# The end of the second experts: a pair ahead of the last triple, downs by column halves, norm rows spread by products

**Trace summary.** How to read it: one execution, slowest core, us unless ns; L and a number is a source line. 1 busy time by engine, 2 the same in 40 slices (tenths; PEclk the granted TensorE clock), 3 DMA queues, 4 the chain that set the end, 5 groups by cost and what they waited for, 6 DMA issues and landing times.

```text
span 1256.7 us, 19932 instructions
## 1 busy us (share of the span) xinstructions
PE 1098.0 (87%) x8894; PEld 618.8 (49%) x8894; DVE 410.5 (33%) x820; ACT 205.4 (16%) x433; POOL 125.9 (10%) x148
## 2 busy tenths in 40 slices
PE   8989999987666766766899999999999999999896
PEld 6744546442222222222364546888878665455342
DVE  5247645111000100100126976653267351110103
ACT  3121433000000000000000002311232032222111
POOL 0000000010000796000003640000000000000000
PEclk8999999999888888888899999999999999999998
DMA  8523648999999999999993475320345769999993
GB/s 301 184 79 135 267 201 363 428 427 427 427 429 425 427 428 428 426 429 426 429 384 111 140 206 207 134 69 14 128 175 226 289 253 398 425 427 424 425 422 124
DMA packets 59623, 379.11 MB, mean 302 GB/s; under 512 B 5775, under 2 KB 9231, under 8 KB 37775
## 3 DMA queue, kind: packets, MB, share of 16 engines
q1 hardware_dynamic: 58048, 370.69, 72.8%
q10 hardware_dynamic: 1486, 7.09, 1.7%
HBM read 375.15 MB, written 1.05 MB: 299 GB/s over the span
## 4 chain that ended last, share of the span: by engine, by line
PE 63%; DMA 30%; DVE 3%; ACT 2%; issue 1%; SPq 0%; DVEq 0%; ACTq 0%
DMA arena<-in_w_expert_up 20%; PE psum L505 12%; PE psum L508 10%; PE psum L1482 4%; PE psum L3022 4%; PE psum L875 4%; PE psum L2424 3%; DMA arena<-in_w_expert_gate 3%; DMA arena<-in_expert_w_in 3%; DMA arena<-in_expert_w_down 2%; PE psum L1515 2%; PE psum L3046 2%; PE psum L2671 2%; PE psum L2520 2%; PE psum L1126 2%; DMA arena<-in_w_expert_down 2%
## 5 line engine op out<-in xcount | busy, mean ns | idle before, releaser
L1482 PE MATMUL psum<-arena 128*32 128x256 f32 x2048 | 145.0, 432 | 88.1 <-DMA arena<-in_w_expert_up 53.9
L505 PE MATMUL psum<-arena 128*128 128x512 f32 x352 | 157.4, 598 | 3.2 <-ACT arena L542 1.6
L1482 PEld LDWEIGHTS psum<-arena 128*32 128x32 f32 x2048 | 69.5, 121 | 164.3 <-DMA arena<-in_w_expert_up 68.3
L1515 PE MATMUL psum<-arena 128*32 128x512 f32 x480 | 117.9, 644 | 15.5 <-DMA arena<-in_w_expert_down 11.1
L508 PE MATMUL psum<-arena 128*128 128x256 f32 x544 | 123.2, 382 | 1.0 <-ACT arena L1963 1.0
L508 PEld LDWEIGHTS psum<-arena 128*128 128x128 f32 x544 | 101.4, 189 | 18.0 <-issue 2.6
L505 PEld LDWEIGHTS psum<-arena 128*128 128x128 f32 x352 | 64.8, 190 | 81.7 <-issue 81.4
L3022 PE MATMUL psum<-arena 128*32 (+2 forms) x608 | 72.3, 605 | 7.8 <-DMA arena<-in_expert_w_in 6.2
L1515 PEld LDWEIGHTS psum<-arena 128*32 128x32 f32 x480 | 29.9, 117 | 92.0 <-issue 66.6
L1551 DVE TENSOR_TENSOR arena<-arena,psum 128x256 f32<-128x256 f32 x16 | 6.8, 422 | 208.3 <-ACT arena L1532 208.3
L1661 POOL TENSOR_TENSOR arena<-arena 128x16 f32<-128x16 f32 (+6 forms) x64 | 43.7, 682 | 153.5 <-DMA arena<-in_ssm_bc 148.6
(11 more groups left out here) (500 smaller groups left out, 1268.9 us busy)
## 6 DMA issues: line engine op xcount, KB each, us to landing
arena<-in_w_expert_gate SPq DMA_DIRECT2D x32, 2048.0 KB, 25.5
arena<-in_w_expert_up SPq DMA_DIRECT2D x32, 2048.0 KB, 26.3
arena<-in_w_expert_down SPq DMA_DIRECT2D x31, 2048.0 KB, 24.1
arena<-in_expert_w_in SPq DMA_DIRECT2D x28, 2048.0 KB, 19.6
arena<-in_w_in SPq DMA_DIRECT2D x19, 2048.0 KB, 8.2
arena<-in_expert_w_down SPq DMA_DIRECT2D x32, 1024.0 KB, 16.6
arena<-in_w_out SPq DMA_DIRECT2D x4, 2048.0 KB, 8.1
arena<-in_expert_w_in SPq DMA_DIRECT2D x8, 1024.0 KB, 10.7
```

Of the source, the lines that this page charges most:

```text
L505: mm = pe.matmul(o, lhs[:, k, sub * P:(sub + 1) * P], w[:, k, :], start=(k == 0), stop=(k == kt - 1))
L1482: mm = pe.matmul(ps[32 * c:32 * c + 32], xin[:, e, k], w[:, j, 256 * n:256 * n + 256], start=(k == 0), stop=(k == KD - 1))
L1515: mm = pe.matmul(y_ps[at:at + 32, 512 * n:512 * n + 512], hid_T4[:, j, half], w[:, j, 512 * n:512 * n + 512], start=(half == 0 and j == 0) ...
```

**Timings so far.**

| what | value |
|---|---|
| median of 3 runs | 1257.16 us (1254.67 to 1259.21) |
| profiled execution, span | 1256.7 us |
| TensorE busy (matmul) | 1098.0 us, 87% |
| VectorE, ScalarE, GpSimd busy | 410.5, 205.4, 125.9 us |
| read from HBM | 375.15 MB, 299 GB/s over the span |
| chain that ended last | TensorE 63%, DMA 30%, VectorE 3%, ScalarE 2% |

**Computes.**

```python
x = layer_norm(DEEPNORM_ALPHA * x + h, ln1_w[l], ln1_b[l])
h = hier_moe(x, router_group_w[l], ..., expert_w_gate[l], expert_w_up[l], expert_w_down[l])
x = layer_norm(DEEPNORM_ALPHA * x + h, ln2_w[l], ln2_b[l])

# hier_moe: 32 experts of inner width 256, two per token, each weighted
hid = silu(xb @ expert_w_gate[e]) * (xb @ expert_w_up[e])
y   = hid @ expert_w_down[e]

# layer_norm
y = (x - mean) * rsqrt(var + LN_EPS) * w + b
```

**Change tried.** The pair's turn runs ahead of the last triple's. Gates and ups of these two turns are loaded and multiplied separately. The last triple's downs are loaded, multiplied, copied and added by column halves of 512. The norm's rows come in as four pieces of 512 numbers on one partition each and are spread to 128 partitions by products with ones, copied out of `y_ps` by ScalarE. Statistics are taken per half; the last quarter of the output is scaled by ScalarE and then multiplied and shifted by GpSimd.

```diff
+W2_SLOT = [e % W2_SLOTS for e in range(3 * TRIPLES - 3)] + [0, 1, 2] + [3, 4]
...
+            turn_number = lambda u: u if u < LAST - 1 else 2 * LAST - 1 - u
...
+            def load_row_parts(sp):
+                for j, (n, c) in enumerate((("ln2_w", 0), ("ln2_w", 512), ("ln2_b", 0), ("ln2_b", 512))):
+                    src = bass.AP(tensor=D["rows"].tensor, offset=row_at[n][0] + c, ap=[[0, 1], [1, 512]])
+                    sp.dma_start(row_parts[32 * j:32 * j + 1], src).then_inc(inc("l2_parts_loaded"), 16)
...
# transfers
-                    for u in (LAST - 2, LAST - 1):
-                        ins(u)
-                    outs(LAST - 2)
-                    ins(LAST)
-                    outs(LAST - 1)
-                    outs(LAST)
-                    sp.wait_ge(*count("m2_in", LAST))
-                    load_last_ln_rows(sp)
+                    load_row_parts(sp)
+                    ins(LAST - 2, LAST - 3)
+                    ins_by_halves(LAST, ("m2_in", LAST - 2), ("m2_in", LAST - 2), "m2_gates_loaded0")
+                    outs(LAST - 2, LAST - 3)
+                    outs(LAST, LAST - 2)
+                    ins_by_halves(LAST - 1, ("m2_in", LAST - 1), ("m2_in", LAST - 1), "m2_gates_loaded1")
+                    sp.wait_ge(*count("m2_down", LAST - 1))
+                    for n in range(2):
+                        for e in experts_of(LAST - 1):
+                            load_half_down(sp, W2_SLOT[e], e, n)
...
# TensorE, new helpers
+                    def gates_of(u):
+                        pe.wait_ge(*count("m2_tokens", 2 * nth(u)))
+                        pe.wait_ge(*count(f"m2_gates_loaded{LAST - u}", 16 * len(experts_of(u))))
+                        half_products_in(tokens_of(u), groups[u], 0)
+                    def ups_of(u):
+                        in_loaded(u)
+                        half_products_in(tokens_of(u), groups[u], 1).then_inc(inc("m2_in"), 1)
+                    def spread_rows(name):
+                        j = 2 * ("ln2_w", "ln2_b").index(name)
+                        for h in range(2):
+                            r = slice(32 * (j + h), 32 * (j + h) + 1)
+                            mm = pe.matmul(y_ps[:, 512 * h:512 * h + 512], routing2.v[r], row_parts[r], start=True, stop=True)
+                        mm.then_inc(inc("l2_spread"), 1)
+                    def last_half(u, n):
+                        pe.wait_ge(*count(f"m2_half_loaded{n}", 16 * len(experts_of(u))))
+                        half_products_down(turned[turn_number(u) % 2], [downs(w) for w in groups[u]], n).then_inc(inc("m2_half_down"), 1)
+                    def add_half(u, n):
+                        pe.wait_ge(*count(f"m2_half{n}", 1))
+                        for t in range(NT):
+                            pe.matmul(bank(2 * t + n), turned[turn_number(u) % 2][:, (2 + t) * P:(3 + t) * P],
+                                      y_sb[:, 512 * n:512 * (n + 1)], start=False, stop=True).then_inc(inc("m2_combined"), 1)
...
# TensorE, order of the last turns
-                    groups[LAST - 1] = weights_of(LAST - 1)
-                    into(LAST - 1)
-                    out_of(LAST - 2, nth(LAST - 1))
-                    turn_of(LAST - 1)
-                    add(LAST - 2)
-                    groups[LAST] = weights_of(LAST)
-                    into(LAST)
-                    out_of(LAST - 1, None)
-                    turn_of(LAST)
-                    add(LAST - 1)
-                    out_of(LAST, None)
-                    add(LAST)
+                    for u in (LAST, LAST - 1):
+                        groups[u] = weights_of(u)
+                    pe.wait_ge(*count("l2_parts_loaded", 64))
+                    pe.wait_ge(*count("m2_tokens", 2 * nth(LAST - 1)))
+                    spread_rows("ln2_w")
+                    gates_of(LAST)
+                    ups_of(LAST)
+                    pe.wait_ge(*count("l2_row", 2))
+                    spread_rows("ln2_b")
+                    pe.wait_ge(*count("l2_row", 4))
+                    out_of(LAST - 2, None)
+                    turn_of(LAST)
+                    add(LAST - 2)
+                    gates_of(LAST - 1)
+                    out_of(LAST, None)
+                    ups_of(LAST - 1)
+                    add(LAST)
+                    turn_of(LAST - 1)
+                    pe.wait_ge(*count("m2_turned_out", LAST + 1))
+                    last_half(LAST - 1, 0)
+                    add_half(LAST - 1, 0)
+                    last_half(LAST - 1, 1)
+                    add_half(LAST - 1, 1)
...
# ScalarE
+                    def take_rows(j):
+                        act.wait_ge(*count("l2_spread", j + 1))
+                        for h in range(2):
+                            act.activation(ln_rows[("ln2_w", "ln2_b")[j]][:, 512 * h:512 * h + 512], y_ps[:, 512 * h:512 * h + 512],
+                                           ACT.Copy).then_inc(inc("l2_row"), 1)
...
# the last norm
+                act.wait_ge(*count("l2_shift", 1))
+                act.activation(x_sb[:, 1, 512:1024], bank(3), ACT.Identity, scale=self.rs[:, 1:2], bias=self.shift)\
+                   .then_inc(inc("l2_normal"), 1)
+            def gpsimd(self, pool):
+                c = slice(512, 1024)
+                pool.wait_ge(*count("l2_normal", 1))
+                pool.tensor_tensor(x_sb[:, 1, c], x_sb[:, 1, c], ln_rows["ln2_w"][:, c], ALU.mult).then_inc(inc("l2_weighted"), 1)
+                pool.wait_ge(*count("l2_weighted", 1))
+                pool.tensor_tensor(x_sb[:, 1, c], x_sb[:, 1, c], ln_rows["ln2_b"][:, c], ALU.add).then_inc(inc("l2_last_out"), 1)
...
-                    for n in range(2):
+                    if t == 1:
+                        dve.scalar_tensor_tensor(self.shift, self.mean_var[1][:, 0:1], -1.0, self.rs[:, 1:2], ALU.mult, ALU.mult)\
+                           .then_inc(inc("l2_shift"), 1)
+                    for n in range(2 - t):
...
-                for t in range(NT):
-                    dve.wait_ge(*count("m2_combined", t + 1))
-                    finish.statistics(dve, t)
+                for n in range(2):
+                    for t in range(NT):
+                        dve.wait_ge(*count("m2_combined", 2 * n + t + 1))
+                        last = finish.half_statistics(dve, t, n)
+                        if n:
+                            step(last)
+                            finish.variance(dve, t)
```

More of the change, by code:

```diff
@@ L81, in shape_constants @@
     put("triple_numbers", np.broadcast_to(c % HALF_ROOM + 1 + HALF_ROOM * (c // HALF_ROOM == 0), (P, 4 * HALF_ROOM)))
-    w2_at = np.array([W2_AT[e % W2_SLOTS] for e in range(3 * TRIPLES)]).reshape(TRIPLES, 3)
+    w2_at = np.array([W2_AT[W2_SLOT[e]] for e in range(3 * TRIPLES)]).reshape(TRIPLES, 3)
     put("w2_first", np.broadcast_to(w2_at[:, 0], (P, TRIPLES)))
@@ L2812, in rows @@
                 dve.tensor_scalar(residual, ident, DEEPNORM_ALPHA, None, ALU.mult).then_inc(inc("r2_rows"), 1)
-            return Stage(tensor=tensor, vector=vector, scalar=scalar, parts=(None, rows, None))
+            return Stage(tensor=tensor, vector=vector, scalar=scalar, v=ones, parts=(None, rows, None))
         routing2 = route2()
@@ L2825, in __init__, with half_statistics, variance @@
                 self.mean_var = [tiny(2) for t in range(NT)]
-                self.ms, self.sd, self.rs, self.unread = tiny(NT), tiny(NT), tiny(NT), tiny(1)
-            def statistics(self, dve, t):
+                self.ms, self.sd, self.rs, self.unread, self.shift = tiny(NT), tiny(NT), tiny(NT), tiny(1), tiny(1)
+            def half_statistics(self, dve, t, n):
+                return dve.bn_stats(self.parts[t][:, 6 * n:6 * n + 6], bank(2 * t + n))
+            def variance(self, dve, t):
                 step = vchain(dve)
-                for n in range(2):
-                    last = dve.bn_stats(self.parts[t][:, 6 * n:6 * n + 6], bank(2 * t + n))
-                step(last)
                 step(dve.bn_aggr(self.mean_var[t], self.parts[t]))
@@ L2886, in experts2, with load_in, down_loads @@
             picked_of = lambda u: pair_picked if u == LAST else picked[u % 2]
-            def load_in(sp, s, e, parts=(0, 1)):
+            row_parts = x_words[:, KD * P + 2 * NT * P:KD * P + 2 * NT * P + 512]
+            def load_row_parts(sp):
+                for j, (n, c) in enumerate((("ln2_w", 0), ("ln2_w", 512), ("ln2_b", 0), ("ln2_b", 512))):
+                    src = bass.AP(tensor=D["rows"].tensor, offset=row_at[n][0] + c, ap=[[0, 1], [1, 512]])
+                    sp.dma_start(row_parts[32 * j:32 * j + 1], src).then_inc(inc("l2_parts_loaded"), 16)
+            def load_in(sp, s, e, parts=(0, 1), sem=None):
                 words = slice(2048 * parts[0], 2048 * parts[-1] + 2048)
                 src = D["expert_w_in_2"][bass.ds(e, 1)].rearrange("o p n -> (o p) n")
-                sp.dma_start(w2[s][:, words], src[:, words]).then_inc(inc(f"m2_in_loaded{s}"), 16)
```

(113 more changed lines are left out.)

53 lines of the change are left out of this document (23 added, 30 removed), and 5 rows, old and new, of the table SHARED.

**Estimate beforehand.** It took TensorE, not transfers, to bound the kernel from 1206.3 us on. Last combine 6.8 us later, tail 2.4 us back: +4.4, cut to +3.8 for possible overlap, giving 1261.0 us, range 1256.0 to 1264.5.

**Outcome.** The edit hardly moved the run time (+0.36%).

The kernel after the change took 1259.95 us (median of 14 runs, 1256.30 to 1265.76); the kernel before, on the same chip, 1255.84 us (14 runs, 1253.57 to 1259.21). The ratio is 1.0036, with a 95% interval of 1.0025 to 1.0046: slower by about 4 us.

What follows compares the result with a forecast made beforehand.

Steps and rivals of the forecast that it cites:

- the ground of the forecast: From 1206.3 us on TensorE bounds the kernel, not transfers; removed or reordered transfers free at most 1.65 us.
- The spread products' size: On TensorE, four products spreading the norm rows cost about 3.7 us if run one after the other.
- one of the two conditions: Strongest way to not slower: spread products overlap in pairs, 1.8 us less; within 0.3% had 0.40, faster 0.14.
- The wait for the copies: Ahead of turn 8's downs, TensorE waits for two ScalarE copies of the second norm row, estimated at 1.4 us.
- The start of the last combine: On TensorE, the last half combine starts near 1249.4 instead of 1242.62, 6.8 us later.
- the last triple's turning, its copy and the wait between column halves: At the end of the new order, these cost about 2.2 us that was hidden or absent before.
- one half combine more: Ahead of the last combine on TensorE, one half combine comes first, costing 1.85 us.
- the waits for transfers: Before the last combine TensorE waits for transfers twice, 1.18 and 0.47 us; the change frees at most 1.65 us.
- The tail: From the last combine's start to the end: about 11.7 us instead of 14.1, so 2.4 us back.
- the statistics: In the tail, taking statistics by halves saves about two of 0.65 us each.
- a small saving: In the tail, moving one half's scaling (1.5 us) to ScalarE and GpSimd saves little; two GpSimd passes follow.
- the other condition: Second part of the strongest way to not slower: two short GpSimd passes, about 0.6 us less, ending at 1259.0.

**Why the forecast of a slower kernel was right.**

**The main cause.** The norm's rows are spread by products on TensorE, in a stretch where TensorE is the engine that everything waits for. On the chain of work that ended last the four products took 1.13 + 1.08 us, and the following downs waited 1.24 us more for ScalarE to copy the second row out of the banks that they write: 3.45 us. The whole stretch, from the in-products of turn 8 (the last that both kernels do alike) to the end of the execution, grew by 70.2 - 66.8 = 3.5 us. With the rows brought by two late transfers again, and all else of the change kept, the stretch was 66.7 us and the kernel took 1256.4 us against 1255.9 us before the change (ratio 1.0007, 0.9996 to 1.0018): the loss is gone.

**TensorE sets this stretch, not the transfers.** This was the ground of the forecast, and it held. Before the change TensorE waited for transfers from turn 9 on only 1.18 and 0.47 us. With the spread products put alone into the old order, those two waits vanished, and the stretch grew by 1.8 us (the 1.57 us taken off that a lower clock cost in that execution) instead of 3.45. The row transfers that the change removes were issued at 1217.3 us, behind the last weights in the queue, and had landed by 1234.9; no engine sat idle for them, and VectorE first uses the rows at 1248.2. They delayed nothing.

**The spread products' size was off.** The forecast counted four products one after the other, 3.7 us, from the 0.93 us that one such product takes in a combine. They took 2.21: the two of a pair, whose single rows lie on different partitions (0 and 32, 64 and 96), ran largely at once, 1.13 us for two. That is what the Trainium skill says in "TensorE: Matmul & The Clock Gate", section "Why this matters for your kernels": products of small contraction on different groups of 32 partitions run side by side. The trace agrees, with 1.13 us for two against 1.98 us for the two full products of a half combine. This overlap was one of the two conditions that the forecast named for a kernel that is not slower; it held, 1.5 us of the 1.8 us set for it, and the kernel was slower all the same. The wait for the copies had been put at 1.4 us and was 1.24.

**The start of the last combine came later by 5.3 us; the forecast had 6.8.** From the end of the wait for the last triple's tokens to the last combine it took 1242.62 - 1206.34 = 36.28 us before and 1243.25 - 1201.68 = 41.57 us after. The terms that the forecast names are 3.7 us for the products, 1.4 for the wait for the copies, 2.2 for the last triple's turning, its copy and the wait between column halves, and 1.85 for one half combine more, less 1.65 for the waits for transfers. They add up to 7.5, not 6.8, and the forecast does not say where the rest went. Against these terms the products were 1.5 us smaller, and turning, copy and wait came to about 1.4 in place of 2.2 (0.5 us more from the turning to the last downs, 0.9 us more in these downs and the waits behind them).

**The tail came back by 1.8 us; the forecast had 2.4.** From the last combine to the end it took 14.1 us before and 12.25 after. The first statistics start 0.86 us sooner after the combine's start (forecast 0.9), and the statistics are 1.3 us shorter (forecast 1.3). From the first scaling to the end it takes 0.3 us longer (8.8 against 8.5 us), where a small saving had been expected: GpSimd's two passes took 1.10 and 1.09 us and ended last. They were the other condition for a kernel that is not slower, and they were not short.

**How much of the number is luck.** The difference forecast was 3.8 us, the medians differ by 4.1 and the stretches by 3.5. The start of the last combine was forecast 1.5 us too late and the tail's gain 0.55 us too large, so two errors partly cancel, and 0.6 us had been taken off for overlapping products. That the forecast comes so near is in part luck; that TensorE's work sets the stretch is not. The 1261.0 us were counted from 1257.16 us, the median of the first three runs of the kernel before, which is 1.3 us above that of the 14.

**The parts add up.** With the new order of turns and the new tail, but whole downs and rows by transfers, the kernel took 1252.5 us against 1255.9 (ratio 0.9975), and the stretch 64.0 us, 2.8 less than before: no wait for transfers, and the pair's in-products start while the last triple's tokens are still being copied. Spreading rows into the same banks ahead of the pair holds TensorE back for those tokens (1.7 us); column halves of the last downs cost 1.1 us (69.2 us with whole downs, 70.2 with halves); products and copies cost 3.45. The sum, 64.0 + 1.7 + 1.1 + 3.45 = 70.25, is the stretch of the changed kernel. The forecast saw only the balance: it did not say that the new order by itself gains.

**What stays open.** The medians differ by 4.1 us and the stretches by 3.5. The rest may be the lower clock described below, which the profiled execution of the changed kernel did not have in this stretch. This is not shown: the mean granted clocks of the timed runs (0.947 to 0.960 for the changed kernel, 0.947 to 0.962 in 28 runs of the kernel before) overlap. The price of the halves rests on traces: four runs with whole downs and the spread products took 1263.0 us though their profiled stretch was 1.07 us shorter than that of the changed kernel, and nothing here explains it.

**What to carry to other kernels.**

Work taken off a queue that nobody waits for, and put on the engine that everybody waits for, costs its time and the waits behind it, less what that engine's own waits absorb: two late transfers of rows were free, and the products in their place cost 3.45 us where no wait was left to fill, 1.8 us in the old order with its two waits for transfers. A change made of several parts is best measured in parts, since a gain of 2.8 us was hidden here under 6.2 us of losses. Where whole spans vary by more than the effect, count from an event that both kernels share.

**What was not expected of the hardware.**

The granted clock fell behind spread products in three of the five executions profiled with them: turn 8's downs took 5.21 us against 3.64 for the last triple's, with the spread alone, at a granted clock of 0.50 from 1214 to 1216.5 us; and the pair's gates took 5.36 us against 3.67 for the ups in two kernels with the second spread between gates and ups, at a mean granted clock of 0.83 from 1205 to 1215 us. TensorE had idled 1.69 us, and then run the single-row products for 1.13 us, just ahead of those gates. In the kernel before, with the same wait of 1.68 us followed by full in-products, in the changed kernel with the rows by transfers and in the new order alone, the granted clock was 1.00 there, in one profiled execution each. Each fall cost 1.6 to 1.7 us. That the products of one row bring it about was not tried apart from the rest, and in two executions with the same wait and the same products, that of the changed kernel among them, the clock did not fall.

A fall does not need such products. In all eight profiled executions the in-products of turn 7 or of turn 8 took 8.6 to 8.8 us in place of 7.07, behind a wait of 2.7 to 3.8 us for weights, as here in the kernel before:

```profile
1167.81 8.77 PE L3022 MATMUL psum<-arena 128*32 x64 [2.92 <-DMA arena<-in_expert_w_in]
```

```profile
1168.00:1172.00 4.00, 4.00 (x24) 1.03 (x20) 0.00 (x0) 0.00 (x0) 0.00 (x0) 0.57 1.04 434
```

One wait of 2.87 us, ahead of turn 7 in the execution where turn 8's in-products were slow, was not followed by a fall.
